# Earlier background tables and stage fences on TensorE in a ten-block model stack on one core

### What does this kernel compute?

```python
def swiglu(h, w_gate_up, w_down):
    gate, up = jnp.split(h @ w_gate_up, 2, axis=-1)
    return (jax.nn.silu(gate) * up) @ w_down

def fourier_mixer(h, w_out):                      # layers 0 and 3
    hg = h.astype(jnp.float32).reshape(b, s, N_FOURIER_GROUPS, FOURIER_GROUP)
    f = jnp.fft.fft2(hg, axes=(1, 3), norm="ortho").real
    return f.reshape(b, s, d).astype(h.dtype) @ w_out

# layer 1: a complex linear state space (S5), scanned over the positions both ways
    dt = jnp.exp(log_dt.astype(f32))[:, None]
    lam_bar = jnp.exp(lam * dt)
    b_bar = ((lam_bar - 1.0) / lam)[..., None] * lax.complex(b_re, b_im)
    bu = lax.complex(jnp.einsum('bsgp,gnp->bsgn', u, b_bar.real),
                     jnp.einsum('bsgp,gnp->bsgn', u, b_bar.imag))
    _, hs = lax.associative_scan(combine, (a, bu), axis=1, reverse=reverse)

# layer 2: dilated attention; each layer:
        x = x + mix.astype(x.dtype)
        h = rms_norm(x, norm_ffn_g[i])
        x = x + swiglu(h, ffn_w_gate_up[i], ffn_w_down[i]).astype(x.dtype)
```

### Which lines change?

TensorE calls the same fences as the other engines. The two marks of a Fourier stage on ScalarE and VectorE move behind the last `bg()`. The background loses six of the steps that did nothing on VectorE and GpSimd (on VectorE, eight empty steps go, and the eight complex products by `u[5], u[6]` are cut in four steps instead of two), so each piece starts six steps earlier.

```diff
@@ fourier_scalar (and fourier_vector in the same way, with dv)
         project_scalar(K, ac, s + 1, m, g, ("ft", s, 7, 1))
-        if m == 7:
-            ac.mark("end", "ac", f"fourier{f}")
         ac.bg()
+    ac.mark("end", "ac", f"fourier{f}")
@@
-PREP_FIRST = 20
+PREP_FIRST = 14
@@ prep_vector
     yield
-    for _ in range(8):
-        yield
     dv.wait_ge(*K.at("p.E"))
     for i in range(8):
         cmul(dv, pw[:, 0, i, :], pw[:, 1, i, :], pw[:, 0, i, :], pw[:, 1, i, :], u[5], u[6], u)
         if i == 7:
             dv.mark("p.w")
-        if i % 4 == 3:
+        if i % 2:
             yield
@@ prep_gpsimd
     po.mark("p.E")
     yield
-    for _ in range(10):
+    for _ in range(4):
         yield
     po.wait_ge(*K.at("p.w"))
@@ tensor
     fourier_tensor(K, pe, 0)
+    fence(K, pe, "fourier0")
     use_ffn(K, 0)
     ffn_tensor(K, pe, 0)
     prep_end(K, pe)
     pe.mark("end", "pe", "prep")
+    fence(K, pe, "prep", *TABLES)
     s5_tensor(K, pe)
+    fence(K, pe, "s5")
     use_ffn(K, 1)
     ffn_tensor(K, pe, 1)
+    fence(K, pe, "ffn1", ("b.rows",))
     attention_tensor(K, pe)
+    fence(K, pe, "attend", ("a.sA", 22), ("a.sA", 23))
     mix_tensor(K, pe, 5)
+    fence(K, pe, "mix")
     use_ffn(K, 2)
     ffn_tensor(K, pe, 2)
+    fence(K, pe, "ffn2")
     use_fourier(K, 3)
     fourier_tensor(K, pe, 3)
+    fence(K, pe, "fourier3")
     use_ffn(K, 3)
     ffn_tensor(K, pe, 3)
+    fence(K, pe, "ffn3")
     mixers_tensor(K, pe)
```

More of the change, by code:

```diff
@@ L712, in fourier_vector @@
         project_vector(K, dv, s + 1, m, nxt, ("pj", s + 1, m))
-        if m == 7:
-            dv.mark("end", "dv", f"fourier{f}")
         dv.bg()
+    dv.mark("end", "dv", f"fourier{f}")
 def fourier_gpsimd(K, po, f):
```

### Where does the old version spend its time?

The page is one execution under the profiler, slowest core; times in us unless marked ns, Lnnn a source line. Parts: engine busy times, 40 slices in busy tenths (PEclk is TensorE's granted clock), DMA queues, the critical chain, the costliest instruction groups (busy, mean ns, idle before and its releaser), DMA issues.

```text
span 3345.3 us, 39200 instructions
## 1 busy us (share of the span) xinstructions
PE 3040.2 (91%) x15982; PEld 2458.2 (73%) x15982; DVE 1561.9 (47%) x2401; ACT 1079.4 (32%) x1651; POOL 270.4 (8%) x228
## 2 busy tenths in 40 slices
PE   6999995579999989999998899997999988988977
PEld 5787874567888777787876588886888866856845
DVE  5776661944434334534334643445443435233144
ACT  4332321243213224525445332223322225212133
POOL 2333330210000000000000200002000001000000
PEclk9999997689999989999999999999999998967578
DMA  3244438343443231122222222221222221100000
GB/s 108 91 141 147 141 114 248 117 136 111 128 126 109 80 101 50 46 95 76 89 70 99 101 98 94 101 95 45 101 89 101 101 84 64 39 26 26 14 26 26
DMA packets 109957, 305.31 MB, mean 91 GB/s; under 512 B 27616, under 2 KB 67872, under 8 KB 80464
## 3 DMA queue, kind: packets, MB, share of 16 engines
q1 hardware_dynamic: 106896, 281.83, 25.6%
q10 hardware_dynamic: 2880, 20.97, 1.7%
HBM read 265.11 MB, written 41.85 MB: 92 GB/s over the span
## 4 chain that ended last, share of the span: by engine, by line
PE 76%; DVE 10%; ACT 4%; issue 3%; POOL 2%; SPq 2%; DMA 1%; DVEq 0%; POOLq 0%; ACTq 0%
PE ps L94 74%; SPq L154 2%; DVE s_ L117 2%; PE ps L99 1%; ACT wh_ L113 1%; POOL s5t_ L117 1%; DVE sg_ L117 1%; DVE H_ L117 1%; DVE wl_ L117 1%; DVE s5t_ L117 1%; DVE htf_ L131 1%; ACT htf_ L113 0%; ACT hh_ L113 0%; DVE s5wn_ L117 0%; DVE ol_ L117 0%
## 5 line engine op out<-in xcount | busy, mean ns | idle before, releaser
L94 PE MATMUL ps<-hh_,wh_ 128*128 128x512 f32 x2184 | 872.1, 399 | 21.1 <-DVE hl_ L117 10.0
L94 PE MATMUL ps<-hl_,wh_ 128*128 128x512 f32 x2184 | 856.9, 392 | 0.0
L94 PE MATMUL ps<-hh_,wl_ 128*128 128x512 f32 x2184 | 856.1, 392 | 0.0
L117 DVE TENSOR_TENSOR wl_<-raw_,wh_ 128x2048 fp32r<-128x2048 f32 x209 | 479.4, 2294 | 551.8 <-ACT wh_ L113 551.7
L113 ACT ACTIVATE wh_<-raw_ 128x2048 fp32r<-128x2048 f32 x209 | 398.9, 1909 | 381.1 <-PE ps L94 368.6
L94 PEld LDWEIGHTS ps<-hh_,wh_ 128*128 128x128 f32 x2184 | 414.1, 190 | 121.7 <-issue 14.7
L94 PEld LDWEIGHTS ps<-hl_,wh_ 128*128 128x128 f32 x2184 | 414.7, 190 | 87.5 <-issue 3.9
L94 PEld LDWEIGHTS ps<-hh_,wl_ 128*128 128x128 f32 x2184 | 413.9, 190 | 88.2
L94 PE MATMUL ps<-ah_,wh_ 128*128 128x512 f32 x704 | 278.8, 396 | 2.0 <-DVE al_ L117 2.0
L94 PE MATMUL ps<-ah_,wl_ 128*128 128x512 f32 x704 | 279.7, 397 | 0.0
L94 PE MATMUL ps<-al_,wh_ 128*128 128x512 f32 x704 | 278.1, 395 | 0.0
(11 more groups left out here) (316 smaller groups left out, 3815.3 us busy)
## 6 DMA issues: line engine op xcount, KB each, us to landing
raw_<-in_w SPq DMA_DIRECT2D x209, 1024.0 KB, 4.9
sO<-s5ce_ SPq DMA_DIRECT2D x32, 256.0 KB, 2.8
sW<-s5wt_ SPq DMA_DIRECT2D x16, 512.0 KB, 2.8
sA<-os_ SPq DMA_DIRECT2D x24, 256.0 KB, 2.1
ol_<-sA SPq DMA_DIRECT2D x24, 256.0 KB, 3.7
sT<-sK SPq DMA_DIRECT2D x32, 128.0 KB, 3.6
sB<-mk_ SPq DMA_DIRECT2D x8, 510.0 KB, 7.8
wh_<-sW ACTq DMA_DIRECT2D x3, 1024.0 KB, 14.1
```

Source lines behind the costliest of these rows:

```text
L94: return self.e.matmul(out, lhsT, rhs, start=start, stop=stop, skip_group_check=True)
L117: return Nothing() if self.e is None else self.e.tensor_tensor(out, a, b, op)
```

### What were the times without the change?

| | before |
|---|---|
| time, median of 3 | 3348.6 us (3347.11 to 3349.08) |
| the profiled execution | 3347.11 us, span 3345.3 us |
| TensorE matmul busy | 3040.2 us, 91% of the span |
| VectorE, ScalarE, GpSimd busy | 1561.9, 1079.4, 270.4 us |
| chain that ended last, TensorE | 76% |
| chain that ended last, SyncE's queue | 2% |

### Faster or slower?

Run time went up by 0.65%.

The changed kernel takes 3369.9 us (median of 5, 3363.82 to 3379.4) against 3349.08 us before (median of 5): a ratio of 1.0065, with a 95% interval of 1.0043 to 1.0089, so 20.8 us slower. The profiled execution took 3369.07 us.

The account below looks back on a forecast made before the run. TensorE was taken to bound the two places where the change acts most, except for waits at stage ends. Terms: 12 + 6 + 6 + 3 + 1 - 14 = 14 us slower, 3362 us, range 3346 to 3374.

Parts of the forecast that it names:

- The clock part: Matmuls behind the waits at mixer ends: slower after the gap, 2 us more each, beside about 4 us of waiting.
- the mixing's transposes: Fence at the transposes of the attention mixing: TensorE gives up 1 us of overlap.
- The first mixer: First fence: VectorE's mark near 134, TensorE loses about 20 us and 2 to the clock, 10 come back; net 12 us.
- the old stall: Start of the background's pieces, 135 to 160: 7.7 idle us at clock 0.80; about 10 us of that come back.
- what the S5 layer gives back: S5 layer's start: `sT` copies end earlier, layer starts some 16 us earlier, less ScalarE's table loads; 14 us back.
- the S5 term: The -14 us in the sum, for the S5 layer's earlier start; its whole 17 us only in the faster case.

### Why the forecast of slower held, and where a term was off

**Main cause: the fences on TensorE.** With the moved steps but no fence on TensorE the kernel took 0.9982 of the time before; with the fences and the old steps 1.0053; with both 1.0065. The loss lies in the three fences behind the S5 layer, the attention mixing and the second Fourier mixer, and in the first one. Without the three the changed kernel took 1.0005, without the first alone 1.0031, without the five others 1.0072. That it became slower, and why, was forecast; the terms of the sum were partly off, and their misses partly cancelled.

**What a fence costs there.** The forecast said that TensorE would wait about 4 us for VectorE's last block at each mixer's end and lose 2 us more to its clock. The three FFN starts behind these mixers came after gaps of 8.92, 4.82 and 2.93 us, where the kernel before had 4.29, none and none. Before, TensorE began the FFN's first product with the blocks that were ready, while VectorE made the others; the fence makes it wait for all eight. Stretch by stretch this cost 4.04 us behind the S5 layer (3 forecast), 9.55 with the attention and its mixing (7) and 4.72 at the second Fourier mixer (6). The clock part was sized well: from the FFN's first matmul to its normalization sum the same 24 matmuls took 7.83 us instead of 5.69 after the attention mixing and 7.17 instead of 5.48 after the second Fourier mixer. Behind the S5 layer, where TensorE had waited before too, they took 7.15 and 7.16 us. The clock shows in the windows view (us; busy time of PE, PEld, DVE, ACT, POOL; granted clock; DMA share; GB/s) of the changed kernel around the FFN start after the mixing:

```profile
1935.00:1945.00 10.00, 5.18 (x15) 3.77 (x14) 6.27 (x8) 4.40 (x5) 0.00 (x0) 0.68 0.31 106
1945.00:1955.00 10.00, 10.00 (x43) 7.89 (x42) 0.80 (x2) 3.24 (x4) 0.00 (x0) 0.98 0.32 107
```

and of the kernel before, the same FFN start:

```profile
1920.00:1930.00 10.00, 10.00 (x43) 7.62 (x42) 6.04 (x8) 6.90 (x8) 0.00 (x0) 1.00 0.30 106
```

The mean granted clock is 0.68 in the stretch with the gap, a mix of the two levels (1.2 and 2.4 GHz), and 1.00, all at 2.4 GHz, where TensorE ran through. The matmul behind the gap took 0.77 us where 0.39 is usual. The Trainium skill, "TensorE: Matmul & The Clock Gate", section "What's actually happening", has it that the throttled state is the default and that activity releases it; these windows agree.

**The five fences that cost nothing.** They stand where the next stage's first matmul needs the sum over all blocks or all of the scores anyway; the forecast gave them 1 us, at the mixing's transposes. Removing them did not make the kernel faster, and ahead of the last mixers it moved no stretch of the trace by more than 0.2 us. TensorE's gap ahead of the mixing's first matmul was 13.19 us before and 12.99 us behind the fence. The 9.55 us of the attention and its mixing are therefore not all a fence's. From the mixing's first matmul to the next sum the time was 78.57 us before, 85.78 in the changed kernel, 85.72 without the five fences and 78.68 without the three: the fence behind the mixing cost about 7.2 us. The attention ahead of it was 2.34 us longer in the changed kernel and 2.52 without any fence on TensorE at its two ends; the cause of that is open.

**The first mixer: right in size, partly by luck, and wrong in part as to the cause.** The forecast was a net 12 us there: 20 us for a fence that waits for the moved steps, 2 for the clock behind it, and 10 given back as the old stall at the start of the background's pieces goes. The traces have 11.81 us at the S5 layer's sum, but both terms were too small. The FFN starts 23.79 us later, and its own sum, behind the first 24 matmuls, comes at 145.87 instead of 119.46 us, 26.41 later where 22 were forecast. From there to the S5 layer's sum 14.60 us come back where 10 were forecast, as TensorE's busy time and its waits show (windows view, before and after):

```profile
119.46:521.67 402.21, 389.63 (x2203) 313.87 (x2202) 266.33 (x334) 115.77 (x151) 132.06 (x80) 0.98 0.40 131
...
145.87:533.48 387.61, 385.29 (x2203) 311.03 (x2202) 244.00 (x277) 115.39 (x150) 97.92 (x61) 1.00 0.43 139
```

TensorE is busy 4.34 us less there and waits 10.26 us less. That the two misses cancel is luck. And the fence is not the whole cause: with the fences taken off, 5.73 us stayed: the moved steps delay the last `hl` itself, from 118.08 to 136.19 us, and the FFN needs it. With the old steps the first fence cost 0.55 us by that sum. So neither half is dear alone in the way the forecast had it: the steps alone cost about half, and the fence adds 6.08 us because it also forbids the blocks that are ready.

**The step that was mis-sized: what the S5 layer gives back.** The forecast had the layer start 16 us earlier, as the blocks could leave when ready, and gave 2 us of that to ScalarE's table loads on the shared DMA engines: 14 us back. The blocks did leave when ready: their first copies to DRAM (`hx`) went out 8.06 us after the normalization's sum instead of 25.56. But the first S5 matmul came only 7.8 us sooner (26.29 us after the sum instead of 34.08), and the whole layer was 3.28 us shorter in the changed kernel. In the six traces with the moved steps the gain was 3 to 8 us, each against the trace with the old steps that has the same fence behind the layer. The copies now run together with ScalarE's eight 1 MB table loads. Before, the first copies were issued 20.9 us after the last of these loads and landed in 2.9 us (median); now they are issued 4.4 us after it and land in 7.4. With six of the loads held back until the first blocks had landed they took 2.8 us, and the first S5 matmul followed 8.3 us after the first copy's issue instead of 18.2 (8.5 before). So about 10 us of the 17.5 went into contention with the loads. In that run the next copies took 19.1 us, and it was no faster (1.0060 of the time before): the contention moved with the loads. That the rest of the missing gain, a second wait for the copied blocks of 10.71 us where it had been 5.60, has the same cause is likely but was not tested. The Trainium skill, "DMA: Bandwidth & Descriptors", section "Issuing engines are not separate DMA queues", says that DMAs started by different engines run on the same 16 DMA engines and interleave; the landing times agree.

**What was not forecast.** The part from the last mixers' sum on became 5.06 us shorter. It was 577.8 to 581.5 us in the five traces with the fence ahead of it, 583.0 and 583.2 us in the two with no fences, and 587.9 us with fences behind the mixers only. TensorE's matmuls in it are the same; they were busy 514.42 us before, 511.35 in the changed kernel and 520.34 with fences behind the mixers only, so more than half of the difference is the same work running faster or slower, not a wait for other engines. Why it does, and whether the fence brings it about, stays open. With the S5 term at its traced size and all else as forecast the sum would have been 3348.6 + 12 + 6 + 6 + 3 + 1 - 3.3 = 3373 us; this gain, larger and smaller fences and the spread between executions make up the rest.

### What carries over to other kernels?

A fence on the engine that bounds the kernel is free where its next instruction needs everything that the fence waits for, and costs a pipeline's tail where a stage hands over block by block: here 4 to 7 us each. Work moved ahead in a background schedule has to be followed to the engine that takes it up: here it delayed the very blocks that the next stage needs, and the fence doubled that. When a transfer is made to start earlier, ask what else is on the DMA engines at the new time: 17.5 us sooner became 3 to 8.

### What did the runs show of the hardware that was not expected?

256 KB copies from SBUF to DRAM landed in 2.8 us (median) with two 1 MB loads from another engine's queue issued ahead of them, in 7.4 us with eight, and in 19.1 us right behind six. A gap of 4.29 us on TensorE ahead of the second FFN was followed by a matmul of 0.47 us before the change and by one of 0.77 us in the changed kernel without its three fences behind the mixers, so the length of a gap alone did not tell the speed behind it. Issuing the 32 copies of the S5 table took SyncE 38.57 us before and 21.88 us in the changed kernel, where they were over before ScalarE asked for its table loads.
